# Long convolutions by matrix DFT: the highest frequency moves into an unused table row

## The chip, the cores and the metric

The kernel runs as one program on the 8 cores of a Trainium2 chip. The metric is device time in microseconds (us) of the slowest core. Each core has TensorE (PE, with its weight loads PEld), VectorE (DVE), ScalarE (ACT), GpSimd (POOL) and SyncE (SP), which issues most DMAs. Every core computes 64 of the 512 latent tokens at the end of the program, but the shared parts (the long convolutions among them) on a slice or in full, as the branch needs it.

## The reference, cut to what matters

One layer of a hybrid transformer trunk. A common input projection feeds three branches (attention, a state-space layer, a gated long convolution), then come a gated merge, an output projection and a SwiGLU feed-forward part. The branch of interest is the long convolution, of order 2, over 512 tokens and 512 channels:

```
def long_conv(u, h_fwd, h_bwd, bias):
    n_fft = 2 * n
    spec_f = rfft(h_fwd, n_fft); spec_b = rfft(h_bwd, n_fft)
    y_f = irfft(rfft(u) * spec_f)[:n]
    y_b = irfft(rfft(u[::-1]) * spec_b)[:n][::-1]
    return y_f + y_b + u * bias

y = v
for o, g in enumerate((g1, g2)):
    y = g * long_conv(y, filt[:, o, 0], filt[:, o, 1], bias[o])
```

A real transform of length 1024 has 513 frequencies. Frequencies 0 and 512 (the highest, whose basis is the alternating sign +1, -1, ...) are purely real: their sine parts are nought.

## The kernel before

The transforms are matmuls with tables of cosines and sines, in a split of two reduced-precision parts: `mm3` (L563 to L565) computes hi*hi, hi*lo and lo*hi, three matmuls for each product. The 512 channels are worked in halves of HC = 256; with two orders this gives four convolutions, `CONVS = [(0, 0), (1, 0), (0, 1), (1, 1)]` (half, order), numbered `it` 0 to 3 here.

Each convolution does the following.

- **Taps.** TensorE makes four tiles of filter taps (`taps`, L984 to L987), DVE multiplies them by a window and folds them by parity (`tap_tile`, `tap_fold`), ACT rounds them (`taps_hi`, into y_hi) and POOL takes the rest (`taps_low`, L2165, into y_lo).
- **Filter spectrum.** `filter_spectrum(it, j)`, j = 0 to 3, 128 frequencies each, 12 matmuls each (L563 to L565), ACT and for the first order DVE scale it into `Gs`.
- **Signal spectrum.** `signal_spectra(it)`, j = 0 to 3 into banks 2, 3, 6, 7, of 12 matmuls each. For `it` 1 and 2 each is preceded by a tile of taps of the next filter.
- **Product.** On DVE, for each j: two products out of PSUM (128x512), a subtraction for the real half, an addition for the imaginary half (128x256 each), result in `tmp[j % 2]`, announced by semaphore `yt`. ACT rounds it to y_hi (L1177), POOL subtracts to get y_lo (L2165, semaphore `ytl`).
- **Inverse.** For order 0, two tiles `("c", it, t)` of 24 matmuls each; for order 1 only the core's own tokens, 16 matmuls (L1067).

Frequency 512 goes its own way. `nyquist` (L991) multiplies filter and signal by an alternating-sign matrix (four matmuls each, L995 and L996, bank 4). DVE then works on one partition: a scaling (L2099), a product (L1600), a rounding (L2104) and the rest (L1603), of 256 elements each, announced by semaphore `nyq`. TensorE waits for `ytl` and then for `nyq` before it begins the inverse, and adds the frequency in with two matmuls of one row (L1056, L1057, or L1069, L1070) at the end of each inverse tile.

Each engine runs its program in order. SP issues the weight loads in one order of planned use. A load waits until its slot is free. The window of convolution 3 lies in such a slot until its second fold is done (`hs` at 8, in `tap_fold(3, 1)`); the weights of the later stages, gate, output projection and feed-forward part, queue behind the load that waits for this. Further ones wait for `("c", 2)`, `("Un", 3)` and the end of the phase. `("Un", it)` was the last matmul of `nyquist` for the signal.

Of the kernel before, what the change touches and what calls it, by code (L numbers as in the profile page):

```python
# [20 lines left out]
F32R = mybir.dt.float32r  # L21
ACT = mybir.ActivationFunctionType
ALU = mybir.AluOpType
# [41 lines left out]
PI = 3.1415925  # L65


C_WIDTHS = [("ID", P), ("GS", 4), ("GCOS", 4), ("GSIN", 4), ("GSINN", 4), ("ALT", P), ("ALTROW", P), ("ALTOWN", P), ("E9", 9), ("FOLD", HP),
            ("PAIR", P), ("SWAP", ROPE), ("ORDER", 2 * NCH), ("EDGE", TH), ("ROPE", 2 * 16), ("VC1", 59), ("VC2", 36), ("VC3", 3)]
C_AT = {}  # L70
C_N = 0
# [18 lines left out]
def build(nc, a, out):  # L90
# [3 lines left out]
    with ctx:  # L94
# [21 lines left out]
        def bank(b, n=512, o=0):  # L116
            return PS[:, 512 * b + o:512 * b + o + n]
# [20 lines left out]
        modc = r("modc", [P, 16])  # L138
        amix = r("amix", [P, 2, KD])
        rs = r("rs", [P, 3, 6, 8])  # L140
        altr = r("altr", [P, P], F32R)
        alt_row = r("alt_row", [1, P], F32R)
        alt_own = r("alt_own", [1, P], F32R)
        tmp = [r(f"tmp{i}", [P, T]) for i in range(3)]
        junk = r("junk", [1, 8])
        ones = r("ones", [P, P])
# [174 lines left out]
        own_raw = r("own_raw", [P, 4, 2, TO])  # L321
        own_ft = r("own_ft", [P, 4, 2, P], F32R)
        parts = [r(f"parts{i}", [P, T]) for i in range(2)]
        nyg = r("nyg", [1, HC])
        nyh = r("nyh", [1, HC], F32R)
        nyl = r("nyl", [1, HC], F32R)
        ysum = r("ysum", [P, HC])


# [13 lines left out]
        for i, at_ in enumerate([R_SPLIT + 8 * K * j for j in range((R_FF - R_SPLIT) // (8 * K))]  # L343
# [56 lines left out]
            "gs",  # L400
            "qs",
            "yt", "yth", "ytl",
            "nyq",
            "ut", "uth", "utl",
            "ys", "eT",
            "ada",
# [95 lines left out]
        def close(ins, which, name):  # L502

            counts[which] = counts.get(which, 0) + 1
            ins.then_inc(mm[which], 1)
            ends[name] = (mm[which], counts[which])
# [11 lines left out]
        def _(pe):  # L518
# [3 lines left out]
            def open_(b, name):  # L522

                if uses[b]:
                    pe.wait_ge(bank_free[b], uses[b])
                uses[b] += 1
                taken[name] = (bank_free[b], uses[b])
# [460 lines left out]
                if t == 3:  # L988
                    used_by(s["hs"], 2 * (it + 1))

            def nyquist(x, o):  # L991

                for k in range(2):
                    hi_, lo_ = x(k)
                    pe.matmul(bank(4, HC, o), altr[:, :], hi_, start=(k == 0), stop=False)  # L995
                    ins = pe.matmul(bank(4, HC, o), altr[:, :], lo_, start=False, stop=(k == 1))  # L996
                return ins

            def filters(it):

                return tuple((lambda k, i=i: tuple(x[:, i, k * HC:(k + 1) * HC] for x in ybuf[it % 2])) for i in range(4))
# [17 lines left out]
                taps(1, j)  # L1019
            for it, (half_, o) in enumerate(CONVS):  # L1020
                y_hi, y_lo = ybuf[it % 2]
                open_(4, ("Ny", it))
                close(nyquist(filters(it)[3], 0), "hy", ("Gn", it))
                if o == 0:
                    pe.wait_ge(s["ul0"], half_ + 1)
                else:
                    pe.wait_ge(s["utl"], 2 * (half_ + 1))
                if it:
                    signal_spectra(it, (lambda j: taps(it + 1, j)) if it < 3 else lambda j: None)
                close(nyquist(signal(half_)[1], HC), "hy", ("Un", it))  # L1030
                mark(("Un", it))
                if it == 2:
                    mark(None)
                if it in (0, 2):
                    ada((0, 3)[it // 2], 5)
                if it + 1 < len(CONVS):
                    for j in range(4):
                        filter_spectrum(it + 1, j)
                else:
                    gate(2, 5)  # L1040
                pe.wait_ge(s["ytl"], 4 * (it + 1))
                pe.wait_ge(s["nyq"], it + 1)
                if o == 0:

                    if half_ == 0:
                        pe.wait_ge(s["iv"], 2)
                    for t in range(2):
                        b = 6 + t
                        open_(b, ("c", it, t))
                        ts = slice(t * P, (t + 1) * P)  # L1050
                        for sign in range(2):
                            for j in range(4):
                                i = (j // 2 + sign) % 2
                                mm3(bank(b, HC, sign * HC), (iv_hi[:, i, j, ts], iv_lo[:, i, j, ts]),
                                    tuple(y[:, j, i * HC:(i + 1) * HC] for y in (y_hi, y_lo)), j == 0, j == 3 and sign == 0)
                        pe.matmul(bank(b, HC, HC), alt_row[:, :], nyh[:, :], start=False, stop=False)  # L1056
                        close(pe.matmul(bank(b, HC, HC), alt_row[:, :], nyl[:, :], start=False, stop=True),  # L1057
                              "hy", ("c", it, t))
                else:

                    if half_ == 0:
                        pe.wait_ge(s["ofl"], 1)
                    open_(6, ("c", it))
                    for j in range(4):
                        for x in range(2):
                            for y in (y_hi, y_lo):
                                pe.matmul(bank(6, HC), own_ft[:, j, x, :], y[:, j, x * HC:(x + 1) * HC],  # L1067
                                          start=(j == 0 and x == 0 and y is y_hi), stop=False)
                    pe.matmul(bank(6, HC), alt_own[:, :], nyh[:, :], start=False, stop=False)  # L1069
                    close(pe.matmul(bank(6, HC), alt_own[:, :], nyl[:, :], start=False, stop=True),  # L1070
                          "hy", ("c", it))

                    pe.wait_ge(s["ys"], half_ + 1)
                    open_(7, ("e", half_))
                    for i in range(2):
                        ins = pe.matmul(bank(7, TO, i * TO), ysum[:, i * P:(i + 1) * P], const("FOLD"), start=True, stop=True)
                    close(ins, "hy", ("e", half_))
                mark(("c", it) if o else ("c", it, 1))
# [501 lines left out]
        def _(dve):  # L1580
# [54 lines left out]
            after().memset(ones[:, :], 1.0)  # L1635
            after().memset(silc[:, :, :], 0.0).then_inc(s["zero"], 1)
            dve.wait_ge(ld["small"], 16)
            after().tensor_copy(altr[:, :], const("ALT"))
            after().tensor_copy(alt_row[:, :], const("ALTROW", 1))
            after().tensor_copy(alt_own[:, :], const("ALTOWN", 1))  # L1640

            for i in range(KD // 2):
                dve.wait_ge(s["sq"], i + 1)
# [436 lines left out]
            for it, (half_, o) in enumerate(CONVS):  # L2080
                for j in range(4):
# [6 lines left out]
                    if j >= 2:  # L2088
# [1 line left out]
                    g = Gs[:, j, :].rearrange("p (r c) -> p r c", r=2)  # L2090
                    uu = bank(b).rearrange("p (r c) -> p r c", r=2)
                    tt(p[:, :], bank(b), Gs[:, j, :], ALU.mult)
                    tt(tmp[2][:, :].rearrange("p (r c) -> p r c", r=2), uu, g[:, ::-1, :], ALU.mult)\
                        .then_inc(bank_free[b], 1)
                    wait(dve, taken[("Us", it, j)])
                    tt(p[:, 0:HC], p[:, 0:HC], p[:, HC:T], ALU.subtract)
                    tt(p[:, HC:T], tmp[2][:, 0:HC], tmp[2][:, HC:T], ALU.add).then_inc(s["yt"], 1)
                wait(dve, ends[("Un", it)])
                link(after().tensor_scalar(nyg[:, :], bank(4, HC)[0:1], 1.0 / 1024, None, ALU.mult))  # L2099
                tt(nyg[:, :], bank(4, HC, HC)[0:1], nyg[:, :], ALU.mult).then_inc(bank_free[4], 1)  # L2100
                wait(dve, taken[("Ny", it)])
                if it:
                    wait(dve, ends[("c", it - 1) if CONVS[it - 1][1] else ("c", it - 1, 1)])
                link(after().tensor_copy(nyh[:, :], nyg[:, :]))  # L2104
                low(nyl[:, :], nyg[:, :], nyh[:, :]).then_inc(s["nyq"], 1)
                if it < 3:
                    for j in range(4):
                        filter_phase(it + 1, j)
# [241 lines left out]
def _constants(core, vectors):  # L2350
# [16 lines left out]
    put("GSIN", gs * np.sin(phase))  # L2367
    put("GSINN", -gs * np.sin(phase))
    sign = np.where(np.arange(P) % 2, -1.0, 1.0)
    put("ALT", np.tile(sign[:, None], (1, P)))  # L2370
    put("ALTROW", np.tile(sign[None, :], (P, 1)))
    put("ALTOWN", np.tile(sign[None, :] * (np.arange(P) < TO), (P, 1)))
    put("E9", np.tile(np.arange(9.0), (P, 1)))
    put("FOLD", np.tile(np.eye(HP), (2, 1)))
    put("PAIR", np.tile(np.eye(HP), (2, 2)))
# [30 lines left out]
    for name, v in vectors.items():  # L2406
        put(name, v)
    turn = np.pi * (np.outer(2 * n[:HT] + 1, freq) % 2048) / 1024
    fwd = np.stack([np.cos(turn), -np.sin(turn)]).reshape(2, 2, P, T).transpose(2, 0, 1, 3)
    inv_ = np.stack([np.cos(turn.T), -np.sin(turn.T)]).reshape(2, 4, P, HT).transpose(2, 0, 1, 3)  # L2410
    turn_own = 2 * np.pi * (np.outer(freq, own + 1) % 1024) / 1024
    t = np.linspace(0.0, 1.0, T)[:, None]
    w = 2 * np.pi * n[:, None] / T
# [6 lines left out]
    tiles = [x[k * P:(k + 1) * P] for k in range(2) for x in (first, second)]  # L2420
    window = np.stack([np.concatenate([np.concatenate([window[t, o, 0, half], window[t + 1, o, 1, half]], axis=1) for t in tiles])
                       for half, o in CONVS])
    pick = np.zeros((T, TO))
    pick[own, np.arange(TO)] = 1.0

    def parts(x):
# [5 lines left out]
    (fwd_hi, fwd_lo), (inv_hi, inv_lo) = parts(fwd), parts(inv_)  # L2432
    got = {"cst": c, "sel": pick.reshape(TT, P, TO).transpose(1, 0, 2), "dft_fw_hi": fwd_hi, "dft_fw_lo": fwd_lo,
           "dft_iv_hi": inv_hi.reshape(P, 2, 4, HT), "dft_iv_lo": inv_lo.reshape(P, 2, 4, HT), "zpos": zpos, "window": window, "krope": krope,
           "dft_own": np.stack([np.cos(turn_own), -np.sin(turn_own)], axis=1)}
    return {k: np.ascontiguousarray(v.astype(np.float32)) for k, v in got.items()}


# [48 lines left out]
```

## Time and profile before

| | |
|---|---|
| median of 3 runs | 656.62 us (654.87 to 657.94) |
| profiled execution, its own time | 653.76 us |
| span of its slowest core (core 3) | 651.9 us |
| spans of the 8 cores | 645.2 to 651.9 us |
| PE busy | 504.4 us (77%) in 2737 matmuls |
| DVE busy | 340.9 us (52%) |
| DMA | 114.17 MB, mean 175 GB/s |

The span runs from the first to the last instruction of a core; the time around it is 1.9 us here. The convolutions lie between 372 and 546 us of the span of core 3, the feed-forward part behind them. The clock column of the views is the granted TensorE clock as a share of full speed (2.4 GHz), so 0.50 is the lower level (1.2 GHz); values between are means.

### The profile page before, as it was taken

The numbers are of one execution on the slowest core, as the hardware profiler recorded it, in microseconds if no ns is written. First come the engines' busy times: TensorE is split into PE (matmuls) and PEld (weight loads), VectorE is DVE, ScalarE is ACT, GpSimd is POOL, SyncE is SP. The second block draws the span as 40 slices with busy tenths as digits, with TensorE's granted clock in tenths as the row PEclk, the third lists the DMA queues.
The fourth block names the chain that finished last, engine by engine and source line by source line (L and its number), as shares of the span: only waits on it lengthen the run. The fifth ranks groups of instructions, "written<-read, shape, count | busy, mean of one in ns | idle before, by whom it ended". The sixth has DMA issues, their size and how long they took to land.

```text
span 651.9 us, 7885 instructions; the slowest of 8 cores (645.2 to 651.9 us)
## 1 busy us (share of the span) xinstructions
PE 504.4 (77%) x2737; PEld 326.4 (50%) x2737; DVE 340.9 (52%) x631; ACT 189.0 (29%) x276; POOL 172.1 (26%) x244
## 2 busy tenths in 40 slices
PE   1762999778997847878889688789589587599863
PEld 1612887666575314466543365378575573233311
DVE  1689731545375434349899644884858863200101
ACT  3436222423342534265750111231131310200200
POOL 0009980000001880077684011321302311000000
PEclk9985999877999868979978757778679778889998
DMA  8999129201820310213699935270111999999991
GB/s 247 339 335 301 45 59 132 65 2 36 251 88 20 122 64 1 81 67 83 245 276 297 315 109 194 67 256 1 65 65 51 310 315 322 349 338 332 331 358 68
DMA packets 39299, 114.17 MB, mean 175 GB/s; under 512 B 2329, under 2 KB 13209, under 8 KB 35676
## 3 DMA queue, kind: packets, MB, share of 16 engines
q1 hardware_dynamic: 35168, 102.64, 49.4%
q10 hardware_dynamic: 4092, 11.02, 6.7%
q8 instruction: 22, 0.36, 0.2%
q14 instruction: 17, 0.14, 0.1%
HBM read 111.83 MB, written 0.26 MB: 172 GB/s over the span
## 4 chain that ended last, share of the span: by engine, by line
PE 45%; DVE 27%; DMA 10%; ACT 6%; issue 5%; SPq 3%; ACTq 1%; DVEq 1%; POOL 1%; POOLq 0%
PE PS L570 11%; DVE tmp L1600 6%; PE PS L563 6%; PE PS L564 5%; PE PS L565 5%; DMA first_plain<-in_ada_w 5%; DVE sz L1600 4%; DMA late_plain<-in_ffn_w_down 3%; SPq L2343 2%; DVE tw L1600 2%; PE PS L984 2%; DMA uch<-us 2%; PE PS L706 2%; DVE sw L1943 1%; PE PS L790 1%
## 5 line engine op out<-in xcount | busy, mean ns | idle before, releaser
L2165 POOL TENSOR_TENSOR y_lo<-tw,y_hi 128x1024 fp32r<-128x1024 f32 x8 | 19.0, 2370 | 109.7 <-ACT y_hi L1177 109.7
L570 PE MATMUL PS<-late_plain,mT 128*64 128x512 f32 (+1 forms) x184 | 39.3, 587 | 1.7 <-ACTq L1549 1.7
L563 PE MATMUL PS<-h_hi,whi 128*128 128x512 f32 x80 | 33.9, 424 | 6.6 <-DVE wlo L1603 6.6
L570 PE MATMUL PS<-plain,silx 128*64 128x512 f32 x128 | 33.6, 682 | 3.5 <-DMA plain<-in_ada_w 3.5
L1603 DVE TENSOR_TENSOR wlo<-raw,whi 128x1024 fp32r<-128x1024 f32 (+1 forms) x14 | 18.2, 1303 | 31.3 <-ACT whi L1170 30.4
L564 PE MATMUL PS<-h_lo,whi 128*128 128x512 f32 x80 | 32.9, 412 | 0.0
L565 PE MATMUL PS<-h_hi,wlo 128*128 128x512 f32 x80 | 32.6, 407 | 0.0
L2165 POOL TENSOR_TENSOR y_lo<-tmp,y_hi 128x512 fp32r<-128x512 f32 x16 | 20.4, 1278 | 41.0 <-ACT y_hi L1177 41.0
L2236 POOL MEMSET cbd<- 128x2048 f32 x1 | 1.8, 1804 | 111.1 <-DVEq L1616 111.1
L1600 DVE TENSOR_TENSOR tmp<-tmp 128x256 f32<-128x256 f32 (+1 forms) x42 | 26.8, 639 | 3.7 <-DVE tmp L1600 0.5
L563 PE MATMUL PS<-y_hi,fw_hi 128*128 128x256 f32 x64 | 20.9, 326 | 7.5 <-POOL y_lo L2165 7.5
L570 PEld LDWEIGHTS PS<-late_plain,mT 128*64 128x64 f32 x184 | 13.3, 142 | 26.6 <-issue 23.5
L1600 DVE TENSOR_TENSOR tmp<-PS,Gs 128x512 f32<-128x512 f32 x32 | 22.1, 692 | 5.9 <-PE PS L565 3.2
L1600 DVE TENSOR_TENSOR tw<-PS,plain 128x512 f32<-128x512 f32 x16 | 11.1, 692 | 26.5 <-PE PS L987 25.8
L1600 DVE TENSOR_TENSOR gF<-PS,gF 128x512 f32<-128x512 f32 (+1 forms) x3 | 1.9, 648 | 42.5 <-PE PS L570 42.0
L606 PE MATMUL PS<-ones,sqc 128*128 128x1 f32 x56 | 12.3, 353 | 14.6 <-DVE sqc L1600 14.6
L563 PE MATMUL PS<-whi,h_hi 128*128 128x512 f32 x32 | 13.5, 422 | 12.3 <-issue 12.3
L1170 ACT ACTIVATE whi<-raw 128x1024 fp32r<-128x1024 f32 (+1 forms) x14 | 14.2, 1014 | 30.3 <-DMA raw<-in_w_in 27.4
L1177 ACT ACTIVATE y_hi<-tmp 128x512 fp32r<-128x512 f32 x16 | 10.1, 630 | 43.0 <-DVE tmp L1600 43.0
L1177 ACT ACTIVATE y_hi<-tw 128x1024 fp32r<-128x1024 f32 x8 | 8.5, 1057 | 47.2 <-DVEq L2021 47.1
L570 PEld LDWEIGHTS PS<-plain,silx 128*64 128x64 f32 x128 | 9.7, 153 | 24.8 <-issue 18.6
L1600 DVE TENSOR_TENSOR tmp<-PS,mxF 128x512 f32<-128x512 f32 x2 | 1.4, 692 | 38.5 <-PE PS L570 38.5
(437 smaller groups left out, 1364.5 us busy)
## 6 DMA issues: line engine op xcount, KB each, us to landing
plain<-in_ada_w SPq DMA_DIRECT2D x21, 1024.0 KB, 11.6
plain<-in_w_in SPq DMA_DIRECT2D x15, 1024.0 KB, 16.4
late_plain<-in_ffn_w_gu SPq DMA_DIRECT2D x13, 1024.0 KB, 22.6
raw<-in_w_in SPq DMA_DIRECT2D x12, 512.0 KB, 6.0
late_plain<-in_ffn_w_down SPq DMA_DIRECT2D x6, 1024.0 KB, 23.9
plain<-in_ffn_w_down SPq DMA_DIRECT2D x5, 1024.0 KB, 23.3
late_plain<-in_ffn_w_gu SPq DMA_DIRECT2D x6, 768.0 KB, 23.4
plain<-in_window SPq DMA_DIRECT2D x4, 1024.0 KB, 12.3
```

What stands on the lines that cost most here:

```text
L563: pe.matmul(o, w[0], x[0], start=first, stop=False)
L564: pe.matmul(o, w[0], x[1], start=False, stop=False)
L565: return pe.matmul(o, w[1], x[0], start=False, stop=last)
L570: ins = pe.matmul(PS[half(hf), 512 * b:512 * b + n], x, w[hf], start=first, stop=last)
L706: ins = pe.matmul(bank(b, 2 * NCH, 2 * NCH * j), uch2[:, 2 * i + j].rearrange("c s m -> c (s m)"), const("ORDER", NCH), start=True, stop=True)
L984: pe.matmul(bank(5, HC), x[:, f0:f0 + P], w[0], start=True, stop=(t > 0))
L1170: after().activation(whi[i][:, 0:kt * n], raw[i][:, 0:kt * n], ACT.Copy).then_inc(s_hi, 1)
L1177: return after().activation(o, i, ACT.Copy)
L1600: return after().tensor_tensor(o, x, y, op)
L1603: return after().tensor_tensor(o, x, hi_.bitcast(F32), ALU.subtract)
L2165: return pool.tensor_tensor(o, x, y, op)
L2343: sp.dma_start(plain_ap(c), plain[c][0]).then_inc(plain_in[slot_of[c]], 16)
```

## The change

The sine row of frequency 0 holds only zeros, both in the forward and in the inverse tables. The change writes the alternating signs there. Slot 0 of the imaginary part then carries the spectrum at frequency 512 rather than a nought. The product of slot 0 has to be made differently: real parts multiply without the subtraction of the imaginary product, and the imaginary slot is the product of the two imaginary slots. A column `LATER` of the constants (0 for the first partition, -1 for the others) makes the first, an extra operation on one partition the second, for j = 0 alone. All of `nyquist`, its tables, the one-partition chain and the matmuls of one row go, with `nyq` and the use of bank 4. `ends["Un", it]` becomes the end of the last signal spectrum. In j = 0 the releases of bank 2 and of `yt` stand behind two drains.

```
-            ("ALT", P), ("ALTROW", P), ("ALTOWN", P)
+            ("LATER", 1)
...
-                open_(4, ("Ny", it))
-                close(nyquist(filters(it)[3], 0), "hy", ("Gn", it))
...
-                close(nyquist(signal(half_)[1], HC), "hy", ("Un", it))
+                ends["Un", it] = ends["Us", it, 3]
...
-                pe.wait_ge(s["nyq"], it + 1)
...
-                        pe.matmul(bank(b, HC, HC), alt_row[:, :], nyh[:, :], start=False, stop=False)
-                        close(pe.matmul(bank(b, HC, HC), alt_row[:, :], nyl[:, :], start=False, stop=True),
-                              "hy", ("c", it, t))
+                        close(ins, "hy", ("c", it, t))
...
-            after().tensor_copy(altr[:, :], const("ALT"))
-            after().tensor_copy(alt_row[:, :], const("ALTROW", 1))
-            after().tensor_copy(alt_own[:, :], const("ALTOWN", 1))
...
+                    ins = tt(tmp[2][:, :].rearrange("p (r c) -> p r c", r=2), uu, g[:, ::-1, :], ALU.mult)
+                    if j:
+                        ins.then_inc(bank_free[b], 1)
+                        wait(dve, taken[("Us", it, j)])
+                        tt(p[:, 0:HC], p[:, 0:HC], p[:, HC:T], ALU.subtract)
+                        tt(p[:, HC:T], tmp[2][:, 0:HC], tmp[2][:, HC:T], ALU.add).then_inc(s["yt"], 1)
+                    else:
+                        later = cst[:, C_AT["LATER"]:C_AT["LATER"] + 1]
+                        after().scalar_tensor_tensor(p[:, 0:HC], p[:, HC:T], later, p[:, 0:HC], ALU.mult, ALU.add)
+                        tt(p[:, HC:T], tmp[2][:, 0:HC], tmp[2][:, HC:T], ALU.add)
+                        link(tt(p[0:1, HC:T], bank(b, HC, HC)[0:1], Gs[0:1, j, HC:T], ALU.mult))
+                        dve.drain().then_inc(bank_free[b], 1)
+                        dve.drain().then_inc(s["yt"], 1)
+                        wait(dve, taken[("Us", it, j)])
-                wait(dve, ends[("Un", it)])
-                link(after().tensor_scalar(nyg[:, :], bank(4, HC)[0:1], 1.0 / 1024, None, ALU.mult))
-                tt(nyg[:, :], bank(4, HC, HC)[0:1], nyg[:, :], ALU.mult).then_inc(bank_free[4], 1)
-                wait(dve, taken[("Ny", it)])
...
-                link(after().tensor_copy(nyh[:, :], nyg[:, :]))
-                low(nyl[:, :], nyg[:, :], nyh[:, :]).then_inc(s["nyq"], 1)
...
+    fwd[:, 1, :, 0] = sign[:, None]
+    inv_[0, 1, 0, :] = np.tile(sign, HT // P)
+    dft_own[0, 1, :] = sign[0:TO]
```

## Rows read from the trace of the kernel before

**Rows 1.** Spans and granted TensorE clock of two cores

```profile
core 0: 651.6 us, clock 0.836
core 3: 651.9 us, clock 0.859
```

**Rows 2.** Windows of core 3: length, busy of five engines, clock, DMA share, GB/s

```profile
504.00:520.00 16.00, 10.40 (x68) 9.56 (x66) 13.77 (x25) 5.90 (x9) 5.13 (x4) 0.79 1.00 306
552.00:600.00 48.00, 38.99 (x184) 14.12 (x186) 5.86 (x13) 5.09 (x9) 0.00 (x0) 0.93 1.00 340
```

**Rows 3.** Issue queue of SP: first late load on core 3, then on core 0

```profile
499.81 0.37 SPq L2343 DMA_DIRECT2D plain<-in_w_in  x1
...
497.02 0.37 SPq L2343 DMA_DIRECT2D plain<-in_w_in  x1
```

**Rows 4.** Chain that ended last: core 3's last load, then two pieces of core 0's

```profile
620.39 20.70 DMA late_plain<-in_ffn_w_down
...
567.29 46.94 PE PS L570 x192
618.32 24.67 PE PS L570 x88
```

**Rows 5.** DMA issues up to 45 us, and the chain of core 3 there

```profile
cst<-in_cst ACTq DMA_DIRECT2D x1, 574.5 KB, 9.5
...
13.02 31.69 DMA first_plain<-in_ada_w
```

**Rows 6.** Timeline of core 3, end of convolution 0's product: DVE, POOL, PE

```profile
431.70 0.41 DVE L1600 TENSOR_TENSOR nyg<-PS,nyg 1x256 f32<-1x256 f32 x1
433.48 0.41 DVE L1603 TENSOR_TENSOR nyl<-nyg,nyh 1x256 fp32r<-1x256 f32 x1
...
432.04 1.26 POOL L2165 TENSOR_TENSOR y_lo<-tmp,y_hi 128x512 fp32r<-128x512 f32 x1 [1.66 <-ACT y_hi L1177]
...
433.99 0.55 PE L563 MATMUL PS<-y_hi,iv_hi 128*128 128x256 f32 x1 [2.50 <-POOL y_lo L2165]
```

**Rows 7.** Chain of core 3 through the inverse of convolution 0 (start, us, what)

```profile
438.71 0.34 PE PS L1056
...
439.19 0.35 PE PS L563
439.54 0.13 PE PS L564
...
442.60 0.34 PE PS L1056
...
443.83 0.74 PE PS L984 x2
```

**Rows 8.** Timeline of DVE, core 3: idle before, and the product for j = 0

```profile
445.87 0.69 DVE L1600 TENSOR_TENSOR tw<-PS,plain 128x512 f32<-128x512 f32 x1 [6.61 <-PE PS L987]
446.70 0.41 DVE L1600 TENSOR_TENSOR tw<-tw,hyb 1x256 f32<-1x256 f32 x1
...
461.09 2.35 DVE L1600 TENSOR_TENSOR tmp<-tmp 128x256 f32<-128x256 f32 x2 [0.45 <-DVE tmp L1600]
...
486.84 0.69 DVE L1600 TENSOR_TENSOR tw<-PS,plain 128x512 f32<-128x512 f32 x1 [4.86 <-PE PS L987]
```

**Rows 9.** Windows of core 3 after TensorE's waits, columns as in rows 2

```profile
434.00:437.30 3.30, 3.30 (x15) 3.30 (x16) 2.87 (x6) 0.00 (x0) 0.00 (x0) 0.50 0.72 295
437.60:443.80 6.20, 6.20 (x42) 5.49 (x40) 1.48 (x3) 1.20 (x2) 0.00 (x0) 0.81 0.00 0
524.10:529.50 5.40, 5.40 (x27) 5.40 (x27) 1.68 (x3) 0.00 (x0) 0.00 (x0) 0.50 0.96 311
```

**Rows 10.** Core 3 between convolutions 2 and 3: DVE, POOL, then the chain

```profile
516.67 0.92 DVE L1600 TENSOR_TENSOR tmp<-parts 128x256 f32<-128x256 f32 x2
...
513.93 1.26 POOL L2165 TENSOR_TENSOR y_lo<-tmp,y_hi 128x512 fp32r<-128x512 f32 x1 [1.66 <-ACT y_hi L1177]
...
524.37 0.32 PE PS L995
```

More of the change, by code:

```diff
@@ L65 @@
 PI = 3.1415925
-C_WIDTHS = [("ID", P), ("GS", 4), ("GCOS", 4), ("GSIN", 4), ("GSINN", 4), ("ALT", P), ("ALTROW", P), ("ALTOWN", P), ("E9", 9), ("FOLD", HP),
+C_WIDTHS = [("ID", P), ("GS", 4), ("GCOS", 4), ("GSIN", 4), ("GSINN", 4), ("LATER", 1), ("E9", 9), ("FOLD", HP),
             ("PAIR", P), ("SWAP", ROPE), ("ORDER", 2 * NCH), ("EDGE", TH), ("ROPE", 2 * 16), ("VC1", 59), ("VC2", 36), ("VC3", 3)]
@@ L140, in build @@
         rs = r("rs", [P, 3, 6, 8])
-        altr = r("altr", [P, P], F32R)
-        alt_row = r("alt_row", [1, P], F32R)
-        alt_own = r("alt_own", [1, P], F32R)
         tmp = [r(f"tmp{i}", [P, T]) for i in range(3)]
@@ L323, in build @@
         parts = [r(f"parts{i}", [P, T]) for i in range(2)]
-        nyg = r("nyg", [1, HC])
-        nyh = r("nyh", [1, HC], F32R)
-        nyl = r("nyl", [1, HC], F32R)
         ysum = r("ysum", [P, HC])
@@ L402, in build @@
             "yt", "yth", "ytl",
-            "nyq",
             "ut", "uth", "utl",
@@ L989, in taps @@
                     used_by(s["hs"], 2 * (it + 1))
[L991 to L997, printed above, removed]
             def filters(it):
@@ L1053, in _ @@
                                 i = (j // 2 + sign) % 2
-                                mm3(bank(b, HC, sign * HC), (iv_hi[:, i, j, ts], iv_lo[:, i, j, ts]),
-                                    tuple(y[:, j, i * HC:(i + 1) * HC] for y in (y_hi, y_lo)), j == 0, j == 3 and sign == 0)
-                        pe.matmul(bank(b, HC, HC), alt_row[:, :], nyh[:, :], start=False, stop=False)
-                        close(pe.matmul(bank(b, HC, HC), alt_row[:, :], nyl[:, :], start=False, stop=True),
-                              "hy", ("c", it, t))
+                                ins = mm3(bank(b, HC, sign * HC), (iv_hi[:, i, j, ts], iv_lo[:, i, j, ts]),
+                                          tuple(y[:, j, i * HC:(i + 1) * HC] for y in (y_hi, y_lo)), j == 0, j == 3)
+                        close(ins, "hy", ("c", it, t))
                 else:
@@ L1066, in _ @@
                             for y in (y_hi, y_lo):
[L1067 to L1071, printed above, removed]
+                                ins = pe.matmul(bank(6, HC), own_ft[:, j, x, :], y[:, j, x * HC:(x + 1) * HC],
+                                                start=(j == 0 and x == 0 and y is y_hi),
+                                                stop=(j == 3 and x == 1 and y is y_lo))
+                    close(ins, "hy", ("c", it))
                     pe.wait_ge(s["ys"], half_ + 1)
@@ L2092, in _ @@
                     tt(p[:, :], bank(b), Gs[:, j, :], ALU.mult)
[L2093 to L2097, printed above, removed]
-                wait(dve, ends[("Un", it)])
-                link(after().tensor_scalar(nyg[:, :], bank(4, HC)[0:1], 1.0 / 1024, None, ALU.mult))
-                tt(nyg[:, :], bank(4, HC, HC)[0:1], nyg[:, :], ALU.mult).then_inc(bank_free[4], 1)
-                wait(dve, taken[("Ny", it)])
-                if it:
-                    wait(dve, ends[("c", it - 1) if CONVS[it - 1][1] else ("c", it - 1, 1)])
-                link(after().tensor_copy(nyh[:, :], nyg[:, :]))
-                low(nyl[:, :], nyg[:, :], nyh[:, :]).then_inc(s["nyq"], 1)
+                    ins = tt(tmp[2][:, :].rearrange("p (r c) -> p r c", r=2), uu, g[:, ::-1, :], ALU.mult)
[12 more added lines that the diff above has]
+                        wait(dve, taken[("Us", it, j)])
                 if it < 3:
@@ L2369, in _constants @@
     sign = np.where(np.arange(P) % 2, -1.0, 1.0)
-    put("ALT", np.tile(sign[:, None], (1, P)))
-    put("ALTROW", np.tile(sign[None, :], (P, 1)))
-    put("ALTOWN", np.tile(sign[None, :] * (np.arange(P) < TO), (P, 1)))
+    put("LATER", -np.minimum(np.arange(P), 1)[:, None])
     put("E9", np.tile(np.arange(9.0), (P, 1)))
@@ L2422, in _constants @@
                        for half, o in CONVS])
+    dft_own = np.stack([np.cos(turn_own), -np.sin(turn_own)], axis=1)
+    dft_own[0, 1, :] = sign[0:TO]
     pick = np.zeros((T, TO))
@@ L2434, in _constants @@
            "dft_iv_hi": inv_hi.reshape(P, 2, 4, HT), "dft_iv_lo": inv_lo.reshape(P, 2, 4, HT), "zpos": zpos, "window": window, "krope": krope,
-           "dft_own": np.stack([np.cos(turn_own), -np.sin(turn_own)], axis=1)}
+           "dft_own": dft_own}
     return {k: np.ascontiguousarray(v.astype(np.float32)) for k, v in got.items()}
```

## The prediction

> **What bounds the kernel now.** I read first the spans of the cores, then the load on the DMA engines by windows, then the chain of waits, and last the timelines of DVE, POOL and PE around each convolution.
>
> The last quarter of the program lives on weight loads. From shortly after 500 us on, the DMA engines of core 3 are busy all the time [rows 2]. The first of these loads leaves at 499.81 us [rows 3], and it leaves then because the second fold of convolution 3's taps frees its slot. The last one lands at 620.39 + 20.70 = 641.09 us [rows 4], 10.8 us before the core's end at 651.9 [rows 1]. So on core 3 the end is that first load's time, A, plus 651.9 - 499.8 = 152.1 us, whatever the engines do in between, as long as the loads never run dry. What is saved before A moves the end; what is saved after A does not.
>
> Core 0 is as late (651.6 us) but ends otherwise. Its chain there is TensorE without a gap, 46.94 us and then 24.67 us [rows 4], at a lower clock (mean 0.836 against 0.859 over the span [rows 1]). On such a core what is saved after A counts too, until the load takes over: its end is A + 154.6 us, against core 3's 152.1, so it has 2.5 us of room above that floor.
>
> Before A the convolutions alternate. While TensorE makes an inverse and the signal spectra of the next convolution, DVE waits for it, 6.61 us in convolution 1 and 4.86 us in convolution 2 [rows 8]. Then DVE's product paces TensorE, and TensorE waits 2.50 us for the inverse [rows 6].
>
> **PE, before A.** I price the removed matmuls by the chain, since starts overlap in the timeline. In the first inverse tile L1056 starts at 438.71, the next tile's L563 at 439.19 and the matmul after at 439.54 [rows 7]: the pair costs 0.48 us. The L563 behind it takes 0.35 us, where its follower in step takes 0.13, so changing from one row to 128 costs another 0.22, which goes too. 0.70 us together. Behind the second tile, from 442.60 to 443.83 us, lie the second pair and the four filter matmuls of `nyquist`, 1.23 us; the taps that follow have the change of shape of their own and keep it. 1.93 us for each such stretch. Two of them lie before A (inverses of convolutions 0 and 1), both on the chain, since DVE waits behind them: -3.86 us. The other `nyquist` matmuls before A lie beside DVE's work: those for filter 0 and signal 0 ahead of a product that DVE reaches later than TensorE, those of the signals of 1 and 2 while DVE folds taps. They cost nothing now and give nothing; TensorE's wait afterwards grows. They would count only if DVE were quicker there by that wait.
>
> **The gate.** The inverse waits for `ytl` and `nyq`. The releaser printed is POOL's y_lo, but POOL ends at 432.04 + 1.26 = 433.30, and PE starts at 433.99. The rest nyl ends at 433.48 + 0.41 = 433.89, 0.10 before the start [rows 6]. So `nyq` is the later one. Without it PE may start about 0.05 us after POOL: g = -0.64 us. Of the 2.6 us of DVE's one-partition chain only this is on the path, since ACT and POOL work beside it.
>
> **What j = 0 gains in length.** The sum in it becomes a scalar_tensor_tensor, of the same width and with the same two inputs in SBUF; I give it nothing. The added operation on one partition, PSUM by SBUF, 256 elements, is the one of L1600 that takes 0.41 us [rows 6]. Around it come a drain ahead, a link, and two drains behind. Between two DVE operations with a wait and a drain lie 446.70 - (445.87 + 0.69) = 0.14 us [rows 8]; I take one such gap ahead and one for the link and drains behind: d = 0.41 + 0.28 = +0.69 us. From below it is 0.41, with gaps that cost nothing; from above 0.41 + 4 x 0.14 = 0.97, a gap for each of the four. Nothing hides d. `yt` of j = 0 comes later, ACT, POOL and the subtraction of j = 1 with it, and each cycle waits for the one before: in j = 0 itself the pair that should take 0.93 takes 2.35 us [rows 8], as it starts under POOL's y_lo and its first half ends only after POOL. The release of bank 2, now behind all this, comes some 1.5 us later; its next user is the filter spectrum j = 2, which starts more than that behind, so it costs nothing.
>
> A page of the Trainium skill, "VectorE: DVE Perf Modes", section "The DRAIN you can't avoid", says that a semaphore after each of a chain of operations costs nothing beyond the flush each has anyway. By it d would be near 0.41, and the time 0.56 us lower; the trace, with 0.14 us in rows 8, does not agree, and I go by the trace.
>
> Before A, d and g come twice: 2 x (0.69 - 0.64) = +0.10 us. The two edits on DVE's side cancel. What the change gives is TensorE's.
>
> **The start.** The constants shrink by 383 of 1149 columns, a third of 574.5 KB, 191.5 KB. The path to the modulation is a load that lands at 13.02 + 31.69 = 44.71 us [rows 5], behind a full queue. At the 306 to 340 GB/s of a full queue [rows 2] 196,096 bytes are 0.6 us. The work behind it on ACT, DVE and POOL has other inputs, so I take -0.5, between 0 and -0.6. The three casts at 10 us lie in front of no one who is late.
>
> **Sum to A:** -3.86 + 0.10 - 0.5 = -4.3 us. Core 3, bound by loads, goes from 651.9 to 647.6.
>
> **After A.** In convolution 2 DVE is on the chain. The next signal starts at 516.67 but needs only POOL's y_lo, over at 513.93 + 1.26 = 515.19 [rows 10]; POOL comes d later and the start becomes about 515.9: -0.7. Then `nyquist` of filter 3 stands alone ahead of the spectra, 0.32 us and three at 5.40 / 27 = 0.20 [rows 9, 10], less 0.11 for the change of shape that the next one takes over: -0.8. Convolution 3 has d and g again (+0.05), and its pair of one row goes before the last copy (-0.48, as in rows 7). -1.9 in all. The releases of the later loads, `("c", 2)` and `("Un", 3)`, come earlier by at least what A does, so the loads don't run dry. Core 0 goes to 651.6 - 4.3 - 1.9 = 645.4 us, A + 152.7, still just above the floor. The slowest is then core 3: the profiled execution goes from 653.76 to 649.5.
>
> The median of the runs shown is 2.9 us above the profiled one, and which sort of core ends last in them isn't known. The gain is 4.3 us for a core bound by loads and 6.2 for one bound by TensorE. I take 4.6, nearer to the first since the slowest of the eight counts: 656.6 - 4.6 = 652.0 us.
>
> **Rivals.** Whatever a measurement of this kernel can tell from no change is about 0.5%, 3.3 us.
>
> *The clock takes part of it back (chance 0.20).* After a wait TensorE stands at 0.50, the lower level: 3.3 us after the wait of 2.50 us, but for at least 5.4 us later on [rows 9]. Matmuls take 0.22 us there against 0.13 at 0.81 [rows 7, 9]. The change makes waits longer, by up to the 2 us of the `nyquist` matmuls that lie in front of them. If each of the two stretches before A stays low 3 us longer, 14 matmuls at 0.09 more each, that is 1.3 us twice: gain 1.8 us, time 654.8. For it: the two lengths of low clock. Against: such stretches are low already, and a wait that is longer need not keep it low longer.
>
> *The loads set the pace regardless (0.10).* If the loads after A move no more than eight cores together can draw, an earlier A only makes them slower. Then the gain is what the last copy saves, near nothing: 656 us. Against it stands that cores with A 2.8 us apart (497.02 and 499.81 [rows 3]) both run the queue full; for it, that core 0, earlier by 2.8 us, ends only 0.3 us earlier.
>
> *Slower (0.06).* The low clock does not lift. Its place is the two stretches before A from the inverse to the last signal spectrum. Of the 48 + 48 matmuls in each some 80 run above the lower level today. If the longer waits kept them low, each at 0.09 us more, a stretch would lose 7.2 us. It decides once 48 more matmuls (4.3 / 0.09) run low, in both stretches together; with all 160 the time is 652.0 + 14.4 = 666.4. Low stretches of 3.3 and 5.4 us in a core busy afterwards speak against so long a spell. The Trainium skill, "TensorE: Matmul & The Clock Gate", section "HAM oscillation — how this bites in real kernels", has gaps in TensorE's work bring the clock down again and again, and so speaks against a change that widens gaps; the trace agrees that the clock is low behind a gap, but each of these gaps is there already.
>
> *More than forecast (0.04).* All cores end by TensorE, and d is 0.49: 6.2 + 0.4 and a little, 649.8 or less.
>
> The forecast itself, a gain of 3.3 to 6.5 us, has 0.60. **Range.** 649.0 to 656.5 leaves out the slower case, part of the second rival and some of the last. Its own range is 650.1 to 653.3. Faster by over 0.5%: 0.60 + 0.04 = 0.64. Slower by over 0.5%: 0.06. Same: 0.30.
>
> **What would show it.** In the changed kernel's trace PE's inverse starts 0.05 to 0.1 us after POOL's last y_lo; DVE's `yt` of j = 0 is 0.5 to 1.0 us later after its first PSUM product; the time from the start of inverse 0 to the first tap product of the next is shorter by 1.9 us; A stands near 495.5 on a core like core 3, and 152 us lie between A and the end. Wrong would be: d above 1.0 us, 0.50 in the clock much longer than 3.3 us after those starts, a DMA share under 0.97 after A, or an end that stays while A moves.

## The result, and the profile after

In 20 runs of each kernel the median fell from 656.40 to 654.62 us. In some runs the cores of one die show a lower clock and the time is longer; all ratios here leave such runs out, and the ratio is 0.9950, 95% interval [0.9932, 0.9968], a gain of 3.3 us. On another chip, beside 23 runs of the kernel before, the changed kernel took 649.30 against 654.64 us, ratio 0.9925 [0.9897, 0.9953], 4.9 us. I had forecast 652.0 from 656.6, a ratio of 0.993, between the two.

The profiled execution took 649.97 us, 3.8 less than before. These are the spans of five of its cores:

```profile
core 0: 647.7 us, clock 0.829
core 2: 647.9 us, clock 0.831
core 3: 648.0 us, clock 0.832
core 4: 643.1 us, clock 0.837
core 5: 648.2 us, clock 0.836
```

The views now follow core 5, the slowest. First what was to change on DVE's side, from the timelines of core 5 (start, us, engine, line; L1579 is the old L1600, L2143 the old L2165, L556 to L558 the three matmuls of `mm3`). The product for j = 0 in convolution 0:

```profile
420.94 1.53 DVE L2078 SCALAR_TENSOR_TENSOR tmp<-tmp,cst 128x256 f32<-128x256 f32 x1
422.55 0.43 DVE L1579 TENSOR_TENSOR tmp<-tmp 128x256 f32<-128x256 f32 x1
423.06 0.41 DVE L1579 TENSOR_TENSOR tmp<-PS,Gs 1x256 f32<-1x256 f32 x1
```

ACT's answer to it, then POOL's last y_lo of the convolution and the start of inverse 0:

```profile
423.69 0.63 ACT L1156 ACTIVATE y_hi<-tmp 128x512 fp32r<-128x512 f32 x1 [4.00 <-DVEq L2082]
...
433.33 1.26 POOL L2143 TENSOR_TENSOR y_lo<-tmp,y_hi 128x512 fp32r<-128x512 f32 x1 [1.66 <-ACT y_hi L1156]
...
434.65 0.42 PE L556 MATMUL PS<-y_hi,iv_hi 128*128 128x256 f32 x1 [1.94 <-POOL y_lo L2143]
```

The addition ends at 422.98. ACT used to start 0.09 us behind it (463.44 and 463.53 in convolution 1 before) and starts 0.71 us behind it now, so the operation on one partition, its link (DVE waits for the semaphore of its own operation) and the drains (instructions that hold DVE until its work so far is done) delay it by 0.62. The scalar_tensor_tensor takes 0.48 us where nothing blocks it (convolution 3), the subtraction 0.43 before. In the other convolutions it runs under POOL's y_lo, and the addition ends when it did: 3.57 us after the start of the first product in convolution 0, 3.58 before. What d comes to is read at POOL's last y_lo of each convolution, from the start of its first product (medians of eight cores): 14.54 us before and 15.18 now in convolution 0, later by 0.64; by 0.70, 0.62 and 0.65 in convolutions 1 to 3. The gate has gone: POOL ends at 434.59 and TensorE starts 0.06 us later, against 0.69 before [rows 6]. g = -0.63 here and -0.64 in most cores.

The two together are seen in one figure. From the first product of convolution 0 to the start of inverse 0 it took 15.23 us before (median of eight cores) and takes 15.23 now.

Then the chain of core 5 through the end of inverse 0, which answers to rows 7:

```profile
437.74 0.13 PE PS L556
437.87 0.13 PE PS L557
438.01 0.13 PE PS L558
...
441.21 0.13 PE PS L558
441.34 0.74 PE PS L977 x2
```

Where pairs of one row stood, after 24 and after 48 matmuls, the steps of 0.13 us run on, and the taps (L977) follow at once, with the same 0.74.

The clock behind TensorE's waits, core 5, in the columns of rows 2 and 9, and under it two windows with the load on the DMA engines:

```profile
434.70:438.00 3.30, 3.30 (x25) 3.30 (x26) 2.66 (x6) 0.01 (x1) 0.00 (x0) 0.81 0.53 217
471.70:478.40 6.70, 5.71 (x26) 5.71 (x27) 5.04 (x11) 3.26 (x6) 0.94 (x1) 0.50 0.00 0
504.00:520.00 16.00, 6.55 (x41) 6.14 (x40) 12.57 (x23) 6.30 (x10) 3.83 (x4) 0.77 1.01 311
552.00:600.00 48.00, 41.54 (x174) 14.22 (x172) 3.78 (x10) 3.01 (x6) 0.00 (x0) 0.82 1.00 339
```

Inverse 0 of core 5 now starts at 0.81, where that of core 3 started at 0.50 before [rows 9]. Inverse 1 (from 472.69) works at 0.50 until 478.4, 5.7 us, where before it had left that level 3.3 us after its start. The loads are as dense as they were [rows 2].

Last the end. The first late load (A) leaves core 5 and core 0 at

```profile
496.81 0.37 SPq L2321 DMA_DIRECT2D plain<-in_w_in  x1
...
489.65 0.37 SPq L2321 DMA_DIRECT2D plain<-in_w_in  x1
```

and the chains of core 3 and of core 0 end with these pieces:

```profile
615.69 21.10 DMA late_plain<-in_ffn_w_down
636.83 2.36 PE PS L563 x8
```

```profile
545.95 10.09 PE PS L563 x32
563.97 47.48 PE PS L563 x192
615.54 23.36 PE PS L563 x88
```

Core 3 is bound by its last load, core 0 by TensorE, and so is core 5, the slowest: no load stands in the last part of its chain, from 549 us on. Four cores end each way; before it was two by their last load, core 3 among them, and six by TensorE. Core 0 was 7 us earlier at A than core 5 and ends only 0.5 us before it: 158.0 us from A to its end, against 151.4. Its output projection took 10.09 us, in cores 1 to 5 7.11 (8.66 and 10.61 in cores 6 and 7), and its feed-forward part ran without a gap.

Over the eight cores, the stretches one by one. The state-space gate product is TensorE's first matmul on the tile ygT, which starts at 374.65 us before (mean of the cores).

| median of 8 cores, us | before | after | after, again | with all PE work | off the chain | on the chain |
|---|---|---|---|---|---|---|
| first product to inverse 0 | 15.23 | 15.23 | 15.23 | 15.23 | 15.22 | 15.23 |
| inverse 0 to the next tap's bias row | 12.72 | 9.56 | 10.06 | 12.75 | 9.56 | 12.37 |
| bias row to inverse 1 | 28.41 | 28.48 | 28.08 | 28.38 | 28.38 | 28.19 |
| inverse 1 to the next bias row | 12.64 | 11.58 | 10.55 | 12.67 | 11.44 | 12.46 |
| state-space gate product to A | 122.17 | 118.78 | 116.77 | 122.57 | 118.69 | 121.57 |
| A to inverse 3 | 42.31 | 41.12 | 40.81 | 41.21 | 40.79 | 41.60 |
| A to the end | 153.11 | 151.44 | 150.92 | 150.20 | 150.88 | 149.52 |

(The bias row is the addition of `hyb` on one partition at t = 0, 446.70 in rows 8. The last four columns are the experiments below.)

### The profile page after: what moved, and what is told of

It is laid out like the page before. It is cut to its first block, busy times and chain, and to the rows that moved or that the text cites. A ratio compares the mean times of both kernels' runs of the same rounds, so it can differ in the third digit from the quotient of the medians.

```text
span 648.2 us, 7775 instructions; the slowest of 8 cores (641.1 to 648.2 us)
## 1 busy us (share of the span) xinstructions
PE 508.6 (78%) x2693; PEld 323.8 (50%) x2693; DVE 336.6 (52%) x616; ACT 189.3 (29%) x276; POOL 171.3 (26%) x244
## 4 chain that ended last, share of the span: by engine, by line
PE 48%; DVE 32%; DMA 6%; issue 5%; ACT 4%; SPq 2%; DVEq 1%; POOL 1%; ACTq 1%; POOLq 0%
PE PS L563 16%; DVE tmp L1579 6%; PE PS L556 6%; DMA first_plain<-in_ada_w 5%; PE PS L557 5%; PE PS L558 5%; DVE sz L1579 4%; DVE tw L1579 2%; PE PS L977 2%; PE PS L699 2%; DVE sw L1579 1%; DVE sw L1919 1%; PE PS L783 1%; PE PS L980 1%; DVE sd L1579 1%
## 5 line engine op out<-in xcount | busy, mean ns | idle before, releaser
L2143 POOL TENSOR_TENSOR y_lo<-tw,y_hi 128x1024 fp32r<-128x1024 f32 x8 | 19.3, 2414 | 104.7 <-ACT y_hi L1156 104.7
L563 PE MATMUL PS<-late_plain,mT 128*64 128x512 f32 (+1 forms) x184 | 44.5, 650 | 1.7 <-ACTq L1528 1.7
L563 PE MATMUL PS<-plain,silx 128*64 128x512 f32 x128 | 36.3, 729 | 3.7 <-DMA plain<-in_ada_w 2.7
L556 PE MATMUL PS<-h_hi,whi 128*128 128x512 f32 x80 | 33.2, 415 | 6.6 <-DVE wlo L1582 6.6
L558 PE MATMUL PS<-h_hi,wlo 128*128 128x512 f32 x80 | 32.1, 401 | 0.0
L2143 POOL TENSOR_TENSOR y_lo<-tmp,y_hi 128x512 fp32r<-128x512 f32 x16 | 20.4, 1277 | 41.9 <-ACT y_hi L1156 41.9
L563 PEld LDWEIGHTS PS<-late_plain,mT 128*64 128x64 f32 x184 | 14.4, 155 | 30.6 <-issue 28.3
L1579 DVE TENSOR_TENSOR gF<-PS,gF 128x512 f32<-128x512 f32 (+1 forms) x3 | 1.9, 647 | 49.4 <-PE PS L563 48.9
L1579 DVE TENSOR_TENSOR tmp<-PS,Gs 128x512 f32<-128x512 f32 (+1 forms) x36 | 23.8, 660 | 6.7 <-PE PS L558 2.3
L556 PE MATMUL PS<-y_hi,fw_hi 128*128 128x256 f32 x64 | 20.8, 324 | 8.1 <-POOL y_lo L2143 8.1
L556 PE MATMUL PS<-whi,h_hi 128*128 128x512 f32 x32 | 13.9, 433 | 14.4 <-issue 13.0
L1579 DVE TENSOR_TENSOR tw<-PS,plain 128x512 f32<-128x512 f32 x16 | 11.1, 692 | 25.0 <-PE PS L980 24.3
L563 PEld LDWEIGHTS PS<-plain,silx 128*64 128x64 f32 x128 | 10.6, 161 | 26.8 <-issue 21.3
L1579 DVE TENSOR_TENSOR tmp<-tmp 128x256 f32<-128x256 f32 (+1 forms) x38 | 20.1, 529 | 2.9
L563 PE MATMUL PS<-plain,ho 128*64 128x512 f32 x96 | 21.5, 600 | 0.0
```

The costliest lines, as they stand in the source:

```text
L556: pe.matmul(o, w[0], x[0], start=first, stop=False)
L558: return pe.matmul(o, w[1], x[0], start=False, stop=last)
L563: ins = pe.matmul(PS[half(hf), 512 * b:512 * b + n], x, w[hf], start=first, stop=last)
L1579: return after().tensor_tensor(o, x, y, op)
L2143: return pool.tensor_tensor(o, x, y, op)
```

## The experiments

All four ran on one chip and share the 23 runs of the kernel before.

**The changed kernel again.** No edit.

> The changed kernel once more, as the yardstick of its neighbours. The theory of terms (each removed or added piece of work on the chain counts by its own duration): inverse 0 starts 15.2 us after the first product of convolution 0, as before, and 0.06 us after POOL's last y_lo; the stretch from a DVE product's end to the next taps is 1.9 us shorter than before at the same clock. Rival, the theory of clock spells: the stretches of inverse 0 and inverse 1 take 9.6 or 10.9 us and 10.8 to 11.7 us, by where TensorE's low clock falls in each core, and the sum before the first late load is 2.6 to 4.9 us less than before, not a fixed 3.8. Ratio to the kernel before 0.993 to 0.997 by both.

Measured: 649.30 us, ratio 0.9925 [0.9897, 0.9953], a little beyond the 0.993 that was the favourable end of both theories, though the interval holds it. Two figures that the theory of terms names came: 15.23 us, and a gate of 0.05 us. Two others missed, by both theories. The stretch of inverse 0 took 9.9 to 10.6 us, not 9.6 or 10.9, and the way from the state-space gate product to A was 5.4 us shorter than before (median), where the one had 3.8 and the other 2.6 to 4.9. The clock differed from the first execution. In part of the convolutions it stood at 1.00 rather than 0.81, here on core 4 (from 436 to 440 us):

```profile
436.00:440.00 4.00, 4.00 (x25) 3.26 (x24) 1.10 (x2) 0.60 (x1) 0.00 (x0) 1.00 0.00 0
```

With it the stretch from the bias row to inverse 1 takes 28.08 rather than 28.48 us in all eight cores. The other kernels bear this out: it takes 27.97 to 28.01 us in the six of their cores that stand at 1.00 behind inverse 0, and 28.35 to 28.50 in the others, but for one with 29.64. From the last bias row to A it is 12.05 rather than 12.46 us. So some 0.8 of the 5.4 us are of this kind and not the change's, in these two stretches alone.

**All of TensorE's removed work put back.** Dummies in the places of the old matmuls; none of DVE's work in the convolutions comes back. The three kernels with dummies have four short DVE operations more at their start, which fill the dummies' operands.

```
+            def nyquist(x, o):
+                pe.wait_ge(bank_free[4], uses[4])
+                for k in range(2):
+                    hi_, lo_ = x(k)
+                    pe.matmul(bank(4, HC, o), altr[:, :], hi_, start=(k == 0), stop=False)
+                    ins = pe.matmul(bank(4, HC, o), altr[:, :], lo_, start=False, stop=(k == 1))
+                return ins
...
+                if it in (0, 1, 2, 3):
+                    nyquist(filters(it)[3], 0)
...
+                if it in (0, 1, 2, 3):
+                    close(nyquist(signal(half_)[1], HC), "hy", ("Un", it))
...
+                        pe.matmul(bank(b, HC, HC), alt_row[:, :], nyz[:, :], start=False, stop=False)
+                        ins = pe.matmul(bank(b, HC, HC), alt_row[:, :], nyz[:, :], start=False, stop=True)
```

> The changed kernel with every removed matmul of the highest frequency put back as a dummy (weights an identity, results unread; the pairs of one row multiply zeros), no DVE work put back. Terms: the two stretches before the first late load are 1.93 us longer each than in the changed kernel at the same clock, the gate stays gone; the whole is 4 us slower than the changed kernel, ratio to before 0.999. Clock spells: the low spell falls as it did before the change, 12.7 us from the start of inverse 0 to the bias row of the next taps in seven of eight cores.

Measured: 653.12 us, ratio 0.9985 [0.9963, 1.0007]. The gain has gone with TensorE's work, though gate, one-partition chain and constants are still those of the changed kernel. So d, g and the constants together are worth at most 0.4%, and perhaps nothing, in the whole. The stretches are back at 12.75 and 12.67 us in the median. The forecast of the low spell held less well: five cores, not seven, have some 12.75 us in the first, two stand at 1.00 behind inverse 0 (11.6 us), and one has no low spell there (11.5 us).

**Only what lay beside DVE's work.** As above, with `it in (0,)` for the filter and all four signals, no pairs.

> The changed kernel with only those dummies put back that lay beside DVE's work: filter 0 (four matmuls), signals 0 to 3 (four each, the ones of 3 after its spectra). Terms: nothing moves, ratio to before as the changed kernel (0.995). Clock spells: nothing is added to the chain, but the spells change place: the stretch of inverse 0 goes from 9.6 back to 10.8 us in most cores and that of inverse 1 from 11.7 to 10.7.

Measured: 650.40 us, ratio 0.9926 [0.9897, 0.9955], the changed kernel's own. Twenty matmuls came back and cost nothing that these intervals could show. The shift of the low clock that the rival expected did not come: the stretches are 9.56 and 11.44 us, as in the first execution of the changed kernel.

**Only what lay on the chain.** Filters 1 to 3 and the pairs of one row, no signals and not filter 0.

> The changed kernel with only those dummies put back that lay on the chain: filters 1 to 3 (four matmuls each behind the inverse) and the pairs of one row. Terms: 1.93 us for each of the two stretches before the first late load and 1.3 us after it; the first late load comes 3.9 us later after the start of the state-space gate product than in the changed kernel, ratio to before 0.999 to 1.001. Rival, that the end is set by the rate of the loads alone: the time is that of the changed kernel within 0.2% though the first late load moves.

Measured: 653.30 us, ratio 0.9999 [0.9973, 1.0025]. The whole gain is gone, and with it the rival that the rate of the loads alone sets the time: A moved, and the end moved with it. A came 2.8 us later after the state-space gate product than in the first execution of the changed kernel, and 4.8 later than in the second, for 3.9 forecast; four of the cores stand at 1.00 behind inverse 0, so the medians compare unlike clocks. From A to the end the cores took 149.5 us (median), no more than in the changed kernel, though eight matmuls were added behind A too. That fits an end bound by loads, and does not show it.

The price of one stretch is clean where the clock is alike: 0.81, with 15 or 16 matmuls at 0.50 within the first 4.2 us of inverse 0. Such a core's inverse 0 and bias row, in the changed kernel (core 4), with the work off the chain (core 4), with all of it (core 4), and with that on the chain (core 2):

```profile
429.74 0.42 PE L556 MATMUL PS<-y_hi,iv_hi 128*128 128x256 f32 x1 [1.55 <-POOL y_lo L2143]
440.59 0.41 DVE L1579 TENSOR_TENSOR tw<-tw,hyb 1x256 f32<-1x256 f32 x1
```

```profile
428.95 0.42 PE L559 MATMUL PS<-y_hi,iv_hi 128*128 128x256 f32 x1 [3.34 <-POOL y_lo L2162]
439.79 0.41 DVE L1594 TENSOR_TENSOR tw<-tw,hyb 1x256 f32<-1x256 f32 x1
```

```profile
430.67 0.42 PE L559 MATMUL PS<-y_hi,iv_hi 128*128 128x256 f32 x1 [3.10 <-POOL y_lo L2166]
443.43 0.41 DVE L1598 TENSOR_TENSOR tw<-tw,hyb 1x256 f32<-1x256 f32 x1
```

```profile
430.30 0.42 PE L559 MATMUL PS<-y_hi,iv_hi 128*128 128x256 f32 x1 [3.70 <-POOL y_lo L2166]
443.07 0.41 DVE L1598 TENSOR_TENSOR tw<-tw,hyb 1x256 f32<-1x256 f32 x1
```

From start to start 10.85 and 10.84 us without the work on the chain, 12.76 and 12.77 with it: 1.92 us. The forecast had 1.93.

Two questions were not tried on the chip: what the time does without the one-partition operation of j = 0, and whether a delay of the same length costs less behind A than ahead of it.

## Why the prediction was right, and where it missed

**PE before A: right.** 1.93 us a stretch forecast, 1.92 measured at the same clock, and its weight in the whole shown from both sides: put back alone (with eight matmuls behind A) it takes the gain away, and what was called free is free.

**Gate and j = 0: right, and they cancel.** g -0.63 for -0.64, d 0.62 to 0.70 for 0.69, and 0.64 in convolution 0. In parts d came otherwise. The drain ahead costs nothing: the operation behind the two products starts 0.07 us after them, where it started 0.10 after them before (convolution 0). The scalar_tensor_tensor is 0.05 us longer, which shows in convolution 3 alone. The gap ahead of the added operation, its link and the drains behind it take 0.21 where I had 0.28. The rule of the Trainium skill ("VectorE: DVE Perf Modes", section "The DRAIN you can't avoid"), by which semaphores add nothing beyond the flush, would have made d 0.41. The delay measured is 0.62 us for an operation of 0.41, but it holds a link and two explicit drains besides the semaphores, and no run here parts them. The 0.14 us of rows 8, which the prediction read as against the rule, hold a wait and a drain in the same way.

**The start: right at its place, not found later.** The constants are 383.0 KB, and the modulation's transposes start at 46.47 us (mean of eight cores) instead of 47.11. In the four executions of the experiments, which all have the narrow constants, they start between 46.31 and 46.46. But the state-space gate product at some 374 us starts at 374.7 in the mean over the five executions with narrow constants and at 374.65 before, with cores from 372 to 378. Whether 0.6 us survive there stays open.

**After A: a term mis-sized.** I forecast -0.7 - 0.8 + 0.05 = -1.45 us from A to inverse 3 and got -1.19. The start of the next signal and the filter's matmuls gave what they should. But DVE stood still for 0.43 us inside the work on the next signal, with no releaser. This is core 5, the first execution:

```profile
515.67 0.43 DVE L1579 TENSOR_TENSOR tmp<-parts 128x256 f32<-128x256 f32 x1
516.52 0.42 DVE L1579 TENSOR_TENSOR tmp<-parts 128x256 f32<-128x256 f32 x1 [0.43 <-issue]
```

Before, a pause like it lay ahead of the rounding of the one-partition chain of convolution 2, where it was removed with the chain in my sum. With the work off the chain put back, a kernel with four more DVE instructions at its start, the same two operations run as one pair:

```profile
511.47 0.92 DVE L1594 TENSOR_TENSOR tmp<-parts 128x256 f32<-128x256 f32 x2
```

and from inverse 2 to the next product it takes 10.57 us instead of 10.92. From A to inverse 3 that kernel takes 40.79 us, 1.52 less than before the change, for the 1.45 of my sum. The pause stands in both executions of the changed kernel and in none of the three kernels with the four operations; what it is, no run shows.

**The rival of the clock: half seen, and not as described.** I gave 0.20 to a low clock that lasts longer behind the longer waits. It did so at inverse 1. TensorE's wait there was 3.4 to 3.8 us before and 3.6 to 4.4 after, and the low spell of 3.1 to 3.9 us became one of 4.9 to 6.1 in six of eight cores, which makes that stretch 11.3 to 11.7 us where 10.75 is reached in the others.

At inverse 0 the wait did not grow in most cores. The eight matmuls of `nyquist` in front went, but the gate's matmuls (L563, x32) ran longer: 10.52 us in core 5, for 8.99 in core 3 before. The wait was 1.5 to 1.95 us in cores 0 to 5, where it had been 2.3 to 2.6 in seven of eight before. The low level vanished in five of these six cores, and the stretch fell by 3.16 us in the median. 1.29 of these are the low level's (9.56 against 10.85 in core 4, which has it). The two nearly make each other up: from the state-space gate product to A the gain is 3.4 us in the median, for 3.8 from the terms. In the second execution the wait is longer again, as here in core 2,

```profile
434.59 0.58 PE L556 MATMUL PS<-y_hi,iv_hi 128*128 128x256 f32 x1 [3.50 <-POOL y_lo L2143]
```

and all eight cores have the low level in inverse 0 (10.06 us for the stretch, with 1.00 granted behind it). With it the gain of the median there is 2.7 us; at inverse 1 the longer spell is in four of its cores.

Over all six executions, 48 cores in all, the low level comes in inverse 0 in 35. In 34 of them TensorE had waited 2.29 us or more just before, and in one 1.55. In the 13 without it the wait was 1.37 to 1.95 us. So the low level goes with how long TensorE stood still, and not with the edit as such: two executions of one kernel differ in it as much as two kernels do. Why the gate's matmuls leave a longer or a shorter wait stays open. The section "HAM oscillation — how this bites in real kernels" of the Trainium skill's "TensorE: Matmul & The Clock Gate", by which gaps bring the clock down, points the same way: the level fell behind the longer gaps, with the one core at 1.55 us as the exception.

**The end: the split was right, its use too hopeful.** The four cores that end by loads took 149.4 to 152.4 us from A to the end after the change; the two such cores before took 149.8 and 152.1. Core 3 came as written: A at 495.57 for 495.5, and 152.4 us to the end for 152. Some luck is in the first, as the cores reach the convolutions anywhere between 372 and 378 us. For cores bound by TensorE I had counted on 6.2 us. Cores 0 and 2 show why not: they were early at A (489.65, the first of all, and 492.60), and took 158.0 and 155.3 us behind it, where the mean clock was 0.77 and 0.79 against 0.81 to 0.83 in the other six. In core 0 3.0 us of it are the longer output projection. Five cores end within 0.5 us of each other, by either sort of end, so a gain of 4 to 6 us forecast for each core's chain came out as 3.3 in one set of runs and 4.9 in the other. What makes the two sets differ is not known.

The term that was mis-sized in the first set is then "I take 4.6": the gain was 3.3, the median came out at 654.62, 2.6 us above the 652.0 and inside the range, with the kernel before at 656.40 in place of 656.6. That the second set lies on the other side, at 4.9, says how much of the nearness is luck.

## What to carry to other kernels

Price a removed instruction by what starts next behind it on the chain, with the change of operand shape that goes with it: twenty-four small matmuls in places where nothing else covers them, sixteen of them ahead of A, were worth all of the gain, and twenty in the shadow of another engine nothing that could be measured. A releaser printed by the profile can be the wrong one by half a microsecond; subtract its end from the start, and where 0.69 us remain instead of 0.05, look for the second semaphore. And if a new operation replaces a wait on the same chain, read both at the same point of that chain, as here 0.64 against 0.64 at the last y_lo.

## What the runs showed that I had not expected

Two DVE pauses of 0.35 to 0.45 us without a releaser come and go with four instructions more or fewer at the start of the program. The granted clock reads 0.81 in one execution and 1.00 in another in the same place of the same kernel, which alone is 0.4 us in a stretch of 28. The low level in inverse 0 comes and goes with the length of the wait ahead of it, even between two executions of one kernel: 1.3 us in a stretch of 10. And the price of a change of shape from one row to 128, 0.22 us each, is nearly as much as the own time of the two matmuls of one row would be at the cadence of their neighbours (0.13 us each).
